# Banks freed in order, half of x split in one VectorE pass, half of the convolution among the natural items

### What does this kernel compute?

```python
xn = rmsnorm(h)                       # g_mix
proj = xn @ w_in                      # sb q,k,v | ml q,k,v,i,f,o | mem q | 3 branch gates
y_sb = stick_breaking(sb_q, sb_k, sb_v)                 # 8 heads x 64
qk = silu(causal_conv(concat(ml_q, ml_k), conv_w, conv_b))   # width 4, per channel
y_ml = rmsnorm(mlstm(qk, ml_v, ml_i, ml_f)) * sigmoid(ml_o)  # 4 heads x 128
kv = rmsnorm(mem) @ w_mem_kv
y_mem = memory_attention(mem_q, kv)                     # 4 heads x 128
merged = sum(sigmoid(gate_i) * (y_i @ w_i_o) for 3 branches)
h = h + merged @ w_out
h = h + peer(rmsnorm(h))              # 16384 one-neuron experts, 8 heads, top 16
```

### What does the change do?

The turns of mem go bank by bank (blocks 0 and 1 in bank 0, and so on), and ScalarE no longer waits for VectorE's low parts; VectorE waits for both blocks of a bank. Each key item is cut into its high and its low half, and the turns of x come after two items, with only one high half between them; each of x's banks is waited for by itself. GpSimd's loop over low parts waits until all low parts of mem are made. For blocks 4 to 7 of x, ScalarE writes 127 times the high part into SBUF, and VectorE makes the low part from the bank in one pass. The root of x's sums is taken after three blocks of x, its reciprocal on VectorE before the second passes; the squares of mem's second tile come after x's blocks. Taking and squaring the memory keys moves behind evictions 2 and 5 of the transposed items. Four of eight convolution groups stay among the transposed items, and four go behind the first two evictions of the natural items, with their silus among ScalarE's natural items. (One merged semaphore of a later stage is left out below.)

```diff
 SCORES_AFTER = {1: (0,), 3: (1, 2), 5: (3, 4), 7: (5, 6), 9: (7, 8), 11: (9, 10), 13: (11, 12), 14: (13,), 15: (14,)}
-CONV_AFTER = {3: 0, 4: 1, 6: 2, 7: 3, 9: 4, 10: 5, 12: 6, 13: 7}
+CONV_AFTER = {4: 0, 7: 1, 10: 2, 13: 3}
+SILU_AFTER = {(2, 0): 4, (2, 1): 5, (3, 0): 6, (3, 2): 7}
 EXP_AFTER, TURN_AFTER = (12, 24, 36, 49), (22, 35, 47, 56)
 SCORE_SLOTS = 8
...
         wr4 = w_r.rearrange("p (s w c) -> p s w c", s=2, w=2)
         projT3 = projT.rearrange("p (g t) -> p g t", t=T)
         mergedT3 = mergedT.rearrange("p (g t) -> p g t", t=T)
+        x_scaled = projT3[:, 0:4, :]
         qryT3 = qryT.rearrange("p (g t) -> p g t", t=T)
         keysT3 = keysT.rearrange("p (g k) -> p g k", k=NKEYS)
         sb_v3 = sb_v.rearrange("p (t c) -> p t c", c=512)
...
         def mem_part(k):
-            return bank(k % 4)[:, k // 4 * MEM:(k // 4 + 1) * MEM]
+            return bank(k // 2)[:, k % 2 * MEM:(k % 2 + 1) * MEM]
         const_set, const_made = sem("const_set"), sem("const_made")
...
                 c_ = slice(i * BANK, (i + 1) * BANK)
                 pool.tensor_tensor(wr4[:, 1, 1, c_], raw3[:, 1, c_], wr4[:, 1, 0, c_].bitcast(F32),
                                    ALU.subtract).then_inc(done, 1)
+            pool.wait_ge(low_made, KD)
             low_ws(2, I_IF - 1)
             low_ws(I_IF + 2, I_KV - 1 - I_IF)
             for n in V_AT[1:]:
...
                          A["w"][weights_of(I_IF) + 1].rearrange("p (k c) -> p k c", c=P)[:, :, 0:MLH]).then_inc(if_in, 16)
             for n in range(4, 8):
                 load_item(n, n % 4)
-            sp.wait_ge(rstd_made, 2)
+            sp.wait_ge(rstd_made, 1)
             sp.dma_start(acts_dram[1, 0, :].rearrange("(p t) -> p t", p=P), rstd[:, 0:TT]).then_inc(row_out, 16)
             sp.wait_ge(row_out, 16)
             sp.dma_start(rstd_p, acts_dram[1, 0, :].partition_broadcast(P)).then_inc(row_in, 16)
...
                 pe.wait_ge(w_hi_ready, n)
-            def key_item(j):
+            def key_high(j):
                 pe.wait_ge(*((w_pool, 1), (w_one_hi, 1), (w_hi_ready, 2), (w_hi_ready, 3))[j])
                 for k in range(2):
...
                                         wr4[:, j % 2, 0, k * BANK:(k + 1) * BANK], start=j + k == 0, stop=False,
                                         skip_group_check=True)
                 ins.then_inc(hi_used, 1)
+
+            def key_low(j):
+
                 if j == 1:
                     pe.wait_ge(w_pool, 2)
                 for k in range(2):
...
             for i in range(MT):
                 pe.wait_ge(mem_in[i], 16)
-                for k in (0, 4, 1, 5, 2, 6, 3, 7):
+                for k in range(KD):
                     ins = turn(mem_part(k)[:, i * P:(i + 1) * P], mems3[:, i, k * P:(k + 1) * P])
                     if i == MT - 1:
                         ins.then_inc(turned, 1)
-            for j in range(4):
-                key_item(j)
-                if j in (1, 2):
-                    pe.wait_ge(low_made, KD)
-                    for i in (2 * j - 2, 2 * j - 1):
-                        pe.wait_ge(x_in[i], 16)
-                        for k in range(KD - 2):
-                            turn_x(i, k)
+            for j in range(2):
+                key_high(j)
+                key_low(j)
+            for i in range(TT):
+                if i == 2:
+                    key_high(2)
+                pe.wait_ge(x_in[i], 16)
+                for k in range(KD - 2) if i else (4, 5, 0, 1, 2, 3):
+                    if i == 0 and k < 4:
+                        pe.wait_ge(low_made, 2 * k + 2)
+                    turn_x(i, k)
+            key_low(2)
+            key_high(3)
+            key_low(3)
             high_ready(I_T)
             pe.wait_ge(low_made, KD + 1)
...
                 if k == 6:
                     act.wait_ge(w_in[1], 16)
                     act.activation(wr4[:, 1, 0, :], raw3[:, 1, :], ACT.Copy, scale=KEEP).then_inc(w_one_hi, 1)
-                act.wait_ge(turned, 2 * (k % 4) + 2)
-                at_least(act, low_made, k - 3)
+                act.wait_ge(turned, k // 2 * 2 + 2)
                 act.activation(mr4[:, 0, k, :], mem_part(k), ACT.Copy,
                                scale=cols[:, C_MEM + k:C_MEM + k + 1]).then_inc(memT_hi, 1)
             high_w(2, 2)
-            square_mem(1)
-            act.activation(roots[:, TT:S_Q], sums[:, TT:S_Q], ACT.Sqrt, bias=eps_col[:, :],
-                           scale=1.0 / D).then_inc(rooted, 1)
             square_x(0)
             square_x(1)
+            square_x(3)
             high_w(3, 3)
+
+            def scaled_x(k):
+                act.wait_ge(xT_hi, k + 1)
+                act.activation(x_scaled[:, k % 4, :], xr4[:, 0, k, :].bitcast(F32), ACT.Copy,
+                               scale=SPREAD - 1.0).then_inc(x_far, 1)
+
             for k in range(KD):
                 if k in (3, 6):
                     n = I_T + k // 6
...
                 act.wait_ge(turned, KD + k + 1)
                 act.activation(xr4[:, 0, k, :], x_bank(k), ACT.Copy,
                                scale=cols[:, C_MIX + k:C_MIX + k + 1]).then_inc(xT_hi, 1)
-
-            square_x(3)
-            act.wait_ge(squared, 1)
-            act.activation(roots[:, 0:TT], sums[:, 0:TT], ACT.Sqrt, bias=eps_col[:, :], scale=1.0 / D).then_inc(rooted, 1)
+                if k == 2:
+                    act.wait_ge(squared, 1)
+                    act.activation(roots[:, 0:TT], sums[:, 0:TT], ACT.Sqrt, bias=eps_col[:, :],
+                                   scale=1.0 / D).then_inc(rooted, 1)
+                if k in (5, 6):
+                    scaled_x(k - 1)
+            scaled_x(6)
+            scaled_x(7)
+            square_mem(1)
+            act.activation(roots[:, TT:S_Q], sums[:, TT:S_Q], ACT.Sqrt, bias=eps_col[:, :],
+                           scale=1.0 / D).then_inc(rooted, 1)
+
+            def silu(g):
+                act.wait_ge(conv_done, g + 1)
+                act.activation(projT3[:, 8 + g, :], conv_out[:, g % 2, :], ACT.Silu).then_inc(silu_done, 1)
+
             for n in range(I_T + 2, I_IF + 3):
                 if n == I_IF:
...
                 high_w(n, n % 4)
                 g = CONV_AFTER.get(n - I_T - 4)
                 if g is not None:
-                    act.wait_ge(conv_done, g + 1)
-                    act.activation(projT3[:, 8 + g, :], conv_out[:, g % 2, :], ACT.Silu).then_inc(silu_done, 1)
+                    silu(g)
             act.wait_ge(if_rows, 1)
             link(act.activation(r_abs, r_zero, ACT.Abs, bias=bif[:, 1:2]))
...
                     n = I_N + 4 * b + j + 2
                     if n > I_N + 2:
                         high_w(n, n % 4)
+                    if (b, j) in SILU_AFTER:
+                        silu(SILU_AFTER[b, j])
             for n in range(I_KV + 2, I_G + GATES_IN_KV):
                 high_w(n, n % 4)
             act.wait_ge(qk_squared, 2)
...
                                   ALU.subtract).then_inc(w_lo_dve, 1)
             def mem_low(k):
-                dve.wait_ge(memT_hi, k + 1)
+                dve.wait_ge(memT_hi, k // 2 * 2 + 2)
                 dve.scalar_tensor_tensor(out=mr4[:, 1, k, :], in0=mem_part(k), scalar=cols[:, C_MEM + k:C_MEM + k + 1],
                                          in1=mr4[:, 0, k, :].bitcast(F32), op0=ALU.mult,
                                          op1=ALU.subtract).then_inc(low_made, 1)
...
             dve.wait_ge(params_in, 16)
             dve.tensor_scalar(qg_scaled[:, :], cols[:, C_QG:C_QG + 1], HD_SCALE, None, ALU.mult)
+            link(dve.tensor_scalar(key_cols[:, 0:KD], cols[:, C_MIX:C_MIX + KD], SPREAD, None, ALU.mult))
             mem_low(0)
             mem_low(1)
             dve.wait_ge(w_pool, 1)
...
             dve.tensor_tensor(wr4[:, 0, 1, BANK:D], raw3[:, 0, BANK:D], wr4[:, 0, 0, BANK:D].bitcast(F32),
                               ALU.subtract).then_inc(w_lo_dve, 1)
             mem_two(0)
-            for k in range(2, KD):
+            for k in range(2, 6):
                 mem_low(k)
                 mem_two(k - 1)
-            mem_two(KD - 1)
-            dve.wait_ge(rooted, 1)
-            dve.reciprocal(rstd[:, TT:S_Q], roots[:, TT:S_Q]).then_inc(rstd_made, 1)
+            mem_low(6)
+            mem_low(7)
+            for k in range(5, KD):
+                mem_two(k)
             dve.wait_ge(x_in[2], 16)
             dve.scalar_tensor_tensor(out=sb_v[:, 0:D], in0=xs3[:, 2, :], scalar=1.0, in1=xs3[:, 2, :], op0=ALU.mult,
                                      op1=ALU.mult, accum_out=sums[:, 2:3]).then_inc(squared, 1)
...
                 dve.scalar_tensor_tensor(out=xr4[:, 1, k, :], in0=xr4[:, 1, k, :].bitcast(F32), scalar=SPREAD,
                                          in1=xr4[:, 0, k, :].bitcast(F32), op0=ALU.mult, op1=ALU.add).then_inc(xT_out, 1)
-            x_low(0)
-            for k in range(1, KD):
+            def x_far_low(k):
+
+                dve.wait_ge(x_far, k - 3)
```

(55 more changed lines are left out.)

### What did one profiled run look like?

One profiled execution on the slowest core, in us unless ns is written; L12 is line 12 of the kernel. 1 busy time (PEld: TensorE's weight loads), 2 busy tenths in 40 slices (PEclk: granted clock), 3 DMA queues, 4 the chain that ended last, 5 costly groups with the idle time before them and its releaser, 6 DMA issues.

```text
span 1525.0 us, 22189 instructions
## 1 busy us (share of the span) xinstructions
PE 1482.0 (97%) x7430; PEld 1216.5 (80%) x7430; DVE 1103.5 (72%) x1890; ACT 749.7 (49%) x939; POOL 423.0 (28%) x188
## 2 busy tenths in 40 slices
PE   7989999999889999999999999999999999999999
PEld 5768777777768888888888888888888888888887
DVE  6884542774957999999699999544666666666665
ACT  6343476646544544444465655544444444444442
POOL 4656523433545578779300000000000000000000
PEclk9999999999989999999999999999999999999999
DMA  5434533325633366666588888897988888888984
GB/s 195 159 122 143 198 104 104 104 83 217 239 124 111 111 214 221 207 215 219 204 311 300 290 315 304 310 322 241 326 293 285 296 285 288 294 285 290 299 280 147
DMA packets 166704, 345.14 MB, mean 226 GB/s; under 512 B 13420, under 2 KB 78956, under 8 KB 164336
## 3 DMA queue, kind: packets, MB, share of 16 engines
q1 hardware_dynamic: 166640, 344.32, 66.3%
HBM read 268.76 MB, written 75.51 MB: 226 GB/s over the span
## 4 chain that ended last, share of the span: by engine, by line
PE 65%; DVE 13%; issue 1%; POOL 1%; ACT 1%; ACTq 0%
PE ps L1144 30%; PE ps L1135 24%; PE ps L1173 4%; PE ps L728 2%; PE ps L1016 1%; DVE top_lists L1967 1%; DVE top_lists L1960 1%; POOL u_r L495 1%; DVE top_in L1961 1%; DVE top_lists L1964 1%; DVE top_lists L1957 1%; DVE mergedT L1890 1%; PE ps L751 1%; DVE h_scaled L1920 1%; PE ps L690 1%
## 5 line engine op out<-in xcount | busy, mean ns | idle before, releaser
L1135 PE MATMUL ps<-hT_r,u_r 128*128 128x512 f32 x2048 | 470.7, 390 | 0.1
L1144 PE MATMUL ps<-v_r,w_pairs 128*128 128x512 f32 x2036 | 461.7, 389 | 0.0
L1135 PEld LDWEIGHTS ps<-hT_r,u_r 128*128 128x128 f32 x2048 | 382.7, 188 | 79.8 <-POOL u_r L495 0.5
L1144 PEld LDWEIGHTS ps<-v_r,w_pairs 128*128 128x128 f32 x2036 | 382.3, 188 | 79.2
L459 POOL TENSOR_TENSOR w_r<-w_raw,w_r 128x1024 fp32r<-128x1024 f32 x93 | 238.5, 2569 | 263.6 <-ACT w_r L1259 174.4
L2106 DVE TENSOR_TENSOR v_r<-vraw,v_r 128x1024 fp32r<-128x1024 f32 x128 | 156.9, 1226 | 148.3 <-ACT v_r L1549 148.3
L1549 ACT ACTIVATE v_r<-vraw 128x1024 fp32r<-128x1024 f32 x128 | 135.7, 1060 | 253.6 <-PE ps L1144 248.7
L1496 ACT ACTIVATE act_stage<-ps 128x512 f32<-128x512 f32 x128 | 76.6, 599 | 227.6 <-PE ps L1135 227.6
L495 POOL TENSOR_TENSOR u_r<-uraw,u_r 128x1024 fp32r<-128x1024 f32 x60 | 172.9, 2892 | 46.7 <-ACT u_r L1477 46.4
L728 PE MATMUL ps<-xT_r,w_r 128*128 128x512 f32 x648 | 158.8, 400 | 8.6 <-DVE pre_stage L1703 4.4
L1259 ACT ACTIVATE w_r<-w_raw 128x1024 fp32r<-128x1024 f32 x99 | 103.9, 1055 | 104.2 <-PE ps L751 46.7
(11 more groups left out here) (261 smaller groups left out, 1510.4 us busy)
## 6 DMA issues: line engine op xcount, KB each, us to landing
uraw<-in_u SPq DMA_DIRECT2D x128, 512.0 KB, 4.7
vraw<-in_v SPq DMA_DIRECT2D x128, 512.0 KB, 5.3
w_raw<-in_w SPq DMA_DIRECT2D x100, 512.0 KB, 3.5
acts_out<-act_stage SPq DMA_DIRECT2D x128, 256.0 KB, 2.3
gates<-stage SPq DMA_DIRECT2D x16, 2048.0 KB, 7.4
g_in<-gates SPq DMA_DIRECT2D x64, 512.0 KB, 6.4
act_in<-acts_out SPq DMA_DIRECT2D x128, 256.0 KB, 5.3
gates_pre<-pre_stage SPq DMA_DIRECT2D x24, 256.0 KB, 2.4
```

The costliest lines, as they stand in the source:

```text
L1135: ins = pe.matmul(bank(s % 2), u2[s][:, w, k * P:(k + 1) * P], hr4[:, w, k, :], start=i == 0, stop=i == 15, skip_group_check=True)
L1144: ins = pe.matmul(bank(2 * q + h), w2[:, s, w, q * P:(q + 1) * P], v2[s][:, w, h * BANK:(h + 1) * BANK], start=start and w == 0, stop=stop ...
```

### How long did it take before?

| | before |
|---|---|
| median of 3 runs | 1521.15 us (1515.63 to 1523.68) |
| profiled execution, its time | 1526.73 us |
| profiled execution, its span | 1525.0 us |
| mean granted TensorE clock | 0.987 |
| TensorE busy | 1482.0 us (97%) |
| VectorE busy | 1103.5 us (72%) |
| ScalarE busy | 749.7 us (49%) |
| GpSimd busy | 423.0 us (28%) |

### What was expected?

The prediction took TensorE to stand still for others, chiefly VectorE, in the opening and the transposed items, with everything later chained behind TensorE. 4.5 + 1.0 + 4 = 9.5 us, from 1521.15 to about 1511.5 us, range 1504 to 1518.5 us.

### Did it help?

Run time went down by 0.94%.

The changed kernel took 1506.47 us (median of 4 runs, 1503.27 to 1507.8), the kernel before 1521.61 us beside it: a ratio of 0.9906, with a 95% interval of 0.9878 to 0.9934. By the ratio that is 14.3 us less (10.0 to 18.6); the two medians lie 15.1 us apart. The profiled execution has a span of 1506.1 us against 1525.0 us, 18.9 us less; the profiled execution of before was the slowest of its kernel, so the difference of the two spans overstates the gain.

The account below looks back on a forecast made before the run.

Parts of the forecast that it names:

- The transposed items: I count 4: Transposed items: four convolutions of about 6.5 us leave VectorE, nearly ending waits of 1.7 and 1.9 us; 4 us gained.
- The 1.0 us wait before the third eviction stage goes: Before the third eviction stage: the row of 1/rms leaves earlier, so the 1.0 us wait goes.
- The opening: 4.5: Opening, turns of x and VectorE's passes over x: 4.5 us counted as gained.
- order of banks and turns: Opening: turned bank by bank, x can start about 3 us sooner, near the 2.89 us that TensorE waits.
- The four passes saved on VectorE: Opening: VectorE's sixteen passes over x, some 0.7 us each, become twelve, so 2.8 us go.
- ScalarE's four new passes: Opening: ScalarE gets four more passes of about 0.7 us, which partly hide, set against the gain.
- The moved convolutions among the natural items: Natural items: two convolutions, 13 us, fill VectorE's 11.78 us idle time; next evictions a little late, priced at nothing.
- The way to a slower kernel: Natural items: moved convolutions conflict with GpSimd's passes; sixteen items wait 0.8 us each, 12.8 us lost, giving 1524.5 us.
- Everything later shifts by the same amount: Behind the natural items: everything later is a chain behind TensorE and shifts by the same amount.

### Why was the prediction right, and too small?

The forecast was 1511.5 us, 9.5 us less than before, within 1504 to 1518.5 us; measured were 1506.47 us and 14.3 us less. The direction, the places and the mechanism were right; two terms of the sum were too small.

The main cause of the measured gain is that four of the eight convolutions left VectorE while the transposed items ran. With all eight put back into the changed kernel, it took 1514.98 us, 6.4 us less than the kernel before instead of 14.3; with that move alone in the kernel before, it took 1511.9 us, 7.6 us less. In the traces the move is worth 7.6 and 8.7 us between the first transposed item and the end of the natural ones, where the whole change gains 10.26 us. The path is one of queues that work in order: a late convolution held its silu on ScalarE, the silu held the high weights behind it, these held GpSimd's low weights, and TensorE stopped. Silus waited 30.7 us for convolutions in the kernel before, 30.7 us with all eight put back, and 2.2 us in the changed kernel.

Point by point:

- "The transposed items: I count 4" is the term that was missed by most. The moved convolutions were priced by the time that TensorE stood idle for late weights; they gained 7.64 us when all else was changed. The idle time that the profile shows is not the whole price of a stop: with the convolutions put back, seven stops show 4.84 us idle (0.17, 0.83, 0.36, 0.36, 0.81, 0.36 and 1.95), and the stretch is 7.64 us longer, with the granted clock at 1.00 in all of it. That is some 0.4 us a stop beyond its idle time, with stops too short to be shown in it. A run of 8 products behind a stop takes 2.11 us, where a stream of 256 takes 58.19 us, or 1.82 us for 8, so 0.29 us of the 0.4 are seen there: the last product of a run ends 0.16 us later than the pace (390 ns mean duration against 227 ns start to start), and the first behind a stop is slower, 504 ns in the mean of the two behind short stops at 30.45 and 31.11 us in the changed kernel. The Trainium skill, on the page "TensorE: Matmul & The Clock Gate" under "Single matmul latency", gives a lone bf16 product of 512 columns a latency of (398 + 512)/2.4, or 379 ns. The mean of 390 ns in a stream is near it, though the profile models these ends; the 504 ns behind a stop are more than it says.
- The profiled execution of the kernel before has another 1.64 us of clock in this stretch, which the prediction did not price. Its stop of 1.95 us was followed by a granted clock of 0.56 and 0.58 from 106 to 110 us, close to 1.2 GHz, and 248 products behind it took 58.15 us; behind the same stop, with the convolutions put back, the clock stayed at 1.00 and they took 56.51 us. One execution of each shows this, so the timed gain need not hold it.
- "The 1.0 us wait before the third eviction stage goes": it went. Of the 10.26 us gained between the first transposed item and the end of the natural ones, 7.64 are the convolutions', and the 0.97 us wait and the 1.64 us of clock account for the other 2.62. Sending the row of 1/rms late cost 0.70 us in the changed kernel.
- "The opening: 4.5": it was 6.06 us in the traces. Some 0.6 us of the difference are in the order of banks and turns, priced at about 3 us and found to be 3.6 us by difference. The four passes saved on VectorE, priced at 2.8 us, measured 2.46 us. The rest is what was taken off for ScalarE's four new passes, 1.3 us by the sum, and these passes cost nothing that shows.
- The moved convolutions among the natural items, priced at nothing, held: TensorE ran from 88.34 to 146.37 us without a stop that shows. Two of them took 11.8 us and not 13 us: the passes of 6.54 us from which the price was taken were among the longer ones (others took 4.33 us). The way to a slower kernel, in which each natural item waits 0.8 us, did not occur.

"Everything later shifts by the same amount" is not shown. Of the 18.9 us between the two profiled spans, 2.4 us lie behind the natural items, where both kernels do the same work. That later part took 1352.7 to 1362.1 us in the six profiled executions, so it moves by more than the difference, and no run ties it to the change.

### What carries over to other kernels?

When an engine with an in-order queue waits for a slow neighbour, whatever stands behind that wait in its queue is late too; count the neighbour's work against the stage's pace, and move what exceeds it to a stage where it idles. Price a stop of the matmul stream at its idle time and a few tenths of a microsecond (0.3 to 0.4 us here), and where many short stops share one cause, price them together. Read a gain in the traces from marks behind the first load, since that load's landing alone moved the start by up to 1.8 us, and look at the granted clock of the stretch before a difference of a microsecond is put down to the change.

### What did the runs show of the hardware?

- VectorE's passes over x that read two operands from SBUF were stretched while GpSimd worked, those that read one operand from PSUM were not. In the changed kernel GpSimd made low weights from 15.78 to 24.5 us and from 25.06 to 27.9 us, and stood idle from there to 32.35 us. The first passes over x's first four blocks (a bank and SBUF) took 743 to 751 ns beside it; their second passes (SBUF alone) took 678 to 2868 ns; the single passes of the later blocks (a bank and SBUF) took 739 to 741 ns while GpSimd was idle:

```profile
L1648 DVE SCALAR_TENSOR_TENSOR xT_r<-ps,cols,xT_r x4: 743/747/751, 19.5 to 22.4; 128x512 fp32r<-128x512 f32 x4
...
L1654 DVE SCALAR_TENSOR_TENSOR xT_r<-xT_r x4: 678/1312/2868, 23.1 to 28.4; 128x512 fp32r<-128x512 f32 x4
...
L1660 DVE SCALAR_TENSOR_TENSOR xT_r<-ps,key_cols,projT x4: 739/740/741, 29.0 to 31.0; 128x512 fp32r<-128x512 f32 x4
```

  These are the instructions of three lines (shortest, median and longest in ns, first and last start). The Trainium skill, "SBUF — State Buffer", under "Terms", says of the port pair that VectorE and GpSimd share that the loser "fully blocks"; the long second passes agree with it.
- The granted clock fell behind a stop of 1.95 us in one execution and not behind the same stop in another; with the convolutions moved alone it fell to 0.55 from 40 to 42 us, behind two stops of 0.77 and 0.76 us. Windows of 2 us, of before and then with the convolutions put back (the clock is the third number from the end):

```profile
106.00:108.00 2.00, 2.00 (x7) 1.57 (x6) 0.24 (x1) 1.97 (x3) 1.06 (x1) 0.56 0.68 242
108.00:110.00 2.00, 2.00 (x6) 1.57 (x6) 0.00 (x0) 1.95 (x3) 0.60 (x1) 0.58 0.78 262
```

```profile
99.70:101.70 2.00, 2.00 (x10) 1.66 (x9) 0.00 (x0) 1.96 (x3) 0.27 (x1) 1.00 0.62 227
101.70:103.70 2.00, 2.00 (x11) 1.65 (x10) 0.00 (x0) 1.97 (x3) 1.40 (x1) 1.00 0.34 127
```
